# Causal mask of an attention kernel: zeros set by GpSimd on the probabilities instead of a mask added by TensorE to the scores

## The diff under test

The mask matmul of the 128 diagonal tiles and the tile `maskb` are gone. GpSimd sets to zero, in place, the part of the probabilities above the diagonal, with one `affine_select` of 128x128 for each diagonal tile, two for each unit that has them. The selects of unit u wait until ScalarE has drained its scores, and PV(u) waits for them through a new semaphore `g_sel`. In GpSimd's list they stand behind the rotation of the last query block (`rotate(3)`) and behind the negation of `nbg_t`, which waits for two small loads (`d_gla`), and ahead of the loads `zg0` and `zg1`.

```diff
+    def n_diag(u):
+        return sum(1 for p, c, hh, k in UN[:u + 1] if k >= 2 * c)
...
         rotate(3)
         e.wait_ge(d_gla, 32)
         engine.tensor_scalar(out=nbg_t, in0=nbg_t, scalar1=-1.0, scalar2=None, op0=ALU.mult).then_inc(g_gcon, 1)
+        for u, (p, c, hh, k2) in enumerate(UN):
+            if k2 >= 2 * c:
+                e.wait_ge(*drained(("S", u)))
+                for m in range(2):
+                    n0 = 128 * (2 * k2 + m - 4 * c)
+                    blk = PT[u % NPT][:, m, n0:n0 + 128]
+                    engine.affine_select(out=blk, in_=blk, pattern=[[1, 128]], compare_op=ALU.is_ge, fill=0.0, base=0, channel_multiplier=-1).then_inc(g_sel, 1)
         load_slot("zg0")
         load_slot("zg1")
...
-                    mm = engine.matmul(bank(b + m)[:, n0:512], ..., start=True, stop=(j < 0))
-                    if j >= 0:
-                        mm = engine.matmul(bank(b + m)[:, n0:n0 + 128], lhsT=ident_b, rhs=maskb, start=False, stop=True)
+                    mm = engine.matmul(bank(b + m)[:, n0:512], ..., start=True, stop=True)
                 last_of(st, mm)
             elif st[0] == "PV":
                 evacuated(("S", u))
+                if n_diag(u) > n_diag(u - 1):
+                    e.wait_ge(g_sel, 2 * n_diag(u))
...
-        TS(out=maskb, in0=iota_i, scalar1=0, scalar2=-30000.0, op0=ALU.is_lt, op1=ALU.mult).then_inc(v_const, 1)
```

More of the change, by code:

```diff
@@ L267, in build_program @@
     ones_b = A.tile(BF16, 128)
-    maskb = A.tile(BF16, 128)
     mask01 = A.tile(BF16, 128)
@@ L448, in build_program @@
     wsm = r3(slots[1][:, 2048:3072], 8)
-    g_const, v_const, g_vones, g_gcon = sem("g_const"), sem("v_const"), sem("g_vones"), sem("g_gcon")
+    g_const, v_const, g_vones, g_gcon, g_sel = sem("g_const"), sem("v_const"), sem("g_vones"), sem("g_gcon"), sem("g_sel")
     d_xs = [sem(f"d_xs{i}") for i in range(NXB)]
@@ L804, in pe_program @@
                         e.wait_ge(d_k1, 32)
-                    mm = engine.matmul(bank(b + m)[:, n0:512], lhsT=Kall[0:96, i, kt * 128:(kt + 1) * 128], rhs=Qall[0:96, i, c * 512 + n0:(c + 1) * 512], start=True, stop=(j < 0))
-                    if j >= 0:
-                        mm = engine.matmul(bank(b + m)[:, n0:n0 + 128], lhsT=ident_b, rhs=maskb, start=False, stop=True)
+                    mm = engine.matmul(bank(b + m)[:, n0:512], lhsT=Kall[0:96, i, kt * 128:(kt + 1) * 128], rhs=Qall[0:96, i, c * 512 + n0:(c + 1) * 512], start=True, stop=True)
                 last_of(st, mm)
@@ L951, in act_program @@
             engine.activation(out=rep[idx].rearrange("p (t h f) -> p t h f", t=NT, h=8), in_=src, func=AF.Sin).then_inc(a_sin, 1)
-        e.wait_ge(v_const, 4)
+        e.wait_ge(v_const, 3)
         e.wait_ge(g_const, 23)
```

## The computation

```python
def mla_attention(q, k, v):
    scale = MLA_QK ** -0.5
    def block(args):
        i, qi = args
        s = jnp.einsum('bqhd,bkhd->bhqk', qi, k) * scale
        qpos = i * Q_BLOCK + jnp.arange(Q_BLOCK)
        s = jnp.where(kpos[None, :] <= qpos[:, None], s, -jnp.inf)
        p = jax.nn.softmax(s, axis=-1)
        return jnp.einsum('bhqk,bkhd->bqhd', p.astype(v.dtype), v)
```

## Where the time went without the edit

| | us |
|---|---|
| time before, median of 3 runs | 836.08 (835.92 to 836.44) |
| time of the profiled execution | 838.29 |
| span of its slowest core | 836.7 |
| spans of all cores | 829.6 to 836.7 |
| TensorE busy | 740.1 (88%) |
| ScalarE busy | 448.1 (54%) |
| VectorE busy | 406.7 (49%) |
| GpSimd busy | 111.6 (13%) |

### One profiled run, no edit

The page is one execution under the profiler, slowest core; times in us unless marked ns, Lnnn a source line. Parts: engine busy times, 40 slices in busy tenths (PEclk is TensorE's granted clock), DMA queues, the critical chain, the costliest instruction groups (busy, mean ns, idle before and its releaser), DMA issues.

```text
span 836.7 us, 12488 instructions; the slowest of 8 cores (829.6 to 836.7 us)
## 1 busy us (share of the span) xinstructions
PE 740.1 (88%) x3888; PEld 357.1 (43%) x3888; DVE 406.7 (49%) x646; ACT 448.1 (54%) x814; POOL 111.6 (13%) x146
## 2 busy tenths in 40 slices
PE   1487886798989999999998888789999999999996
PEld 0334433344444444443335554444444444444442
DVE  5478765435434322156655666652222243333666
ACT  4567546678877888856666566542222211111443
POOL 3063332000000000000001222220600050000000
PEclk9789899999999999999999999999999999999998
DMA  9932707000000000060041000039641200000486
GB/s 170 203 108 86 108 13 125 1 1 14 1 14 1 1 2 1 1 101 0 1 65 38 1 1 2 1 55 211 107 77 31 41 10 1 1 1 1 157 292 256
DMA packets 31391, 48.10 MB, mean 57 GB/s; under 512 B 6608, under 2 KB 23888, under 8 KB 31328
## 3 DMA queue, kind: packets, MB, share of 16 engines
q0 software_dynamic: 22000, 19.47, 16.3%
q1 hardware_dynamic: 9328, 27.84, 10.9%
HBM read 56.80 MB, written 8.39 MB: 78 GB/s over the span
## 4 chain that ended last, share of the span: by engine, by line
PE 70%; DVE 9%; ACT 8%; issue 8%; DMA 3%; POOL 1%; DVEq 1%; ACTq 0%; POOLq 0%
PE psum L922 13%; PE psum L805 7%; PE psum L932 7%; PE psum L917 7%; PE psum L835 7%; PE psum L742 6%; PE psum L823 5%; PE psum L851 3%; PE psum L911 3%; PE psum L709 3%; DMA arena<-w_ukv 2%; PE psum L842 2%; DVE arena L1317 2%; ACT arena L1006 2%; PE psum L882 1%
## 5 line engine op out<-in xcount | busy, mean ns | idle before, releaser
L1006 ACT ACTIVATE arena<-psum 128x1024 bf16<-128x1024 f32 (+1 forms) x160 | 146.8, 934 | 47.6 <-PE psum L805 30.7
L1096 ACT ACTIVATE arena<-psum 128x512 f32<-128x512 f32 x64 | 38.2, 597 | 156.7 <-PE psum L922 156.7
L922 PE MATMUL psum<-arena 128*128 128x512 bf16 x512 | 121.0, 379 | 0.0
L805 PE MATMUL psum<-arena 96*128 96x512 bf16 (+1 forms) x320 | 90.3, 351 | 7.4 <-ACT arena L1006 6.7
L851 PE MATMUL psum<-arena 128*128 128x512 bf16 x384 | 90.1, 383 | 1.3 <-ACT arena L1062 1.3
L823 PE MATMUL psum<-arena 128*128 128x512 bf16 (+1 forms) x320 | 85.9, 350 | 0.0
L742 PE MATMUL psum<-arena 128*128 128x512 bf16 x256 | 74.9, 382 | 2.6 <-DVE arena L1176 2.5
L922 PEld LDWEIGHTS psum<-arena 128*128 128x128 bf16 x512 | 50.1, 98 | 60.4
L1246 DVE TENSOR_TENSOR arena<-psum,arena 64x512 bf16<-64x512 f32 x32 | 22.0, 689 | 88.6 <-ACT arena L1022 88.5
L917 PE MATMUL psum<-arena 128*128 128x512 bf16 x256 | 60.5, 379 | 0.0
L835 PE MATMUL psum<-arena 128*128 128x512 bf16 x256 | 58.2, 380 | 0.0
(11 more groups left out here) (146 smaller groups left out, 1139.6 us busy)
## 6 DMA issues: line engine op xcount, KB each, us to landing
arena<-x SPq DMA_DIRECT2D x32, 512.0 KB, 6.4
arena<-w_in POOLq DMA_DIRECT2D x11, 1024.0 KB, 11.3
out<-arena SPq DMA_DIRECT2D x16, 512.0 KB, 4.2
arena<-w_proj_gla POOLq DMA_DIRECT2D x2, 1024.0 KB, 15.8
arena<-w_out POOLq DMA_DIRECT2D x2, 1024.0 KB, 10.6
arena<-w_proj_mla POOLq DMA_DIRECT2D x1, 1024.0 KB, 12.7
arena<-w_in POOLq DMA_DIRECT2D x3, 256.0 KB, 16.8
arena<-arena SPq DMA_DIRECT2D x12, 64.0 KB, 2.4
```

What stands on the lines that cost most here:

```text
L805: mm = engine.matmul(bank(b + m)[:, n0:512], lhsT=Kall[0:96, i, kt * 128:(kt + 1) * 128], rhs=Qall[0:96, i, c * 512 + n0:(c + 1) * 512], s ...
L922: mm = engine.matmul(bank(b), lhsT=wg[:, kc, cols], rhs=hT[:, kc, sl], start=(kc == 0), stop=(kc == 7))
L1006: engine.activation(out=PT[u % NPT][:, :, n0:512], in_=bank2(b)[:, :, n0:512], func=AF.Exp, scale=SCALE).then_inc(B.drained[b], 1)
L1096: engine.activation(out=yt[n % 2], in_=bank(b), func=AF.Tanh, scale=0.5).then_inc(B.drained[b], 1)
```

## Timing with the edit

The kernel now needs 2.2% more time.

The kernel after takes 853.72 us (median, 852.74 to 855.71) against 836.0 us before. The ratio of the means is 1.0219, 95% interval 1.0192 to 1.0247. It is slower by about 18 us, and inside the predicted range. The times here leave out the executions in which the cores of one die had a lower granted clock than the others and the time was some per cent longer; the kernel after had one such among its four (913.44 us), and with it the median is 854.72 us.

A forecast was written before the change was run, and what follows sets the result against it. The prediction took the attention to be bound by TensorE's list. Its terms, 15.7 (late start) - 5 (mask matmuls) + 2 (select waits) + 1 (lower clock), were summed to about +13 us, so 849 us, range 843 to 856.

The forecast's parts named there:

- The late start: Start of the attention: PV(0) waits for the first select behind nbg_t's negation, about 143.5 instead of 127.75 us; 15.7 us lost.
- The way to the other side: Attention start: small loads land by 131 us, start costs about 4 us, masks save 7 us; 833 us; chance of faster 0.04.
- No later wait gave it back: After PV(0): TensorE's later work stands behind it and later idle times come again, so nearly all 15.7 us stay lost.
- The lower clock: TensorE after the long idle time at the attention's start: it may be granted a lower clock, 1 us.
- The mask matmuls: Diagonal tiles on TensorE: 128 mask matmuls of about 0.06 us are about 7 us; 5 counted, as ScalarE's Exp limits next.
- Waits for the selects: Steady part of the attention, right after the end of a block: PV waits for two selects between Exp and PV, 2 us.

## Afterwards

### Why the prediction was right: one late start, and a saving that the selects eat in part

**The main cause.** Nearly the whole loss is one wait at the start of the attention. GpSimd takes its list in order, and the change put the first select (the operation that zeroes a tile of probabilities above the diagonal) behind an unrelated operation, a negation that waits for small loads. On the slowest core TensorE stood idle for 15.31 us before the first product of probabilities and values. With this wait alone put into the kernel before (mask matmuls kept, no selects) the time was 853.3 us, 1.0217 of before; the full change gave 1.0219.

**The late start: forecast 15.7 us, right.** The mean over the cores of the first such product moved from 122.5 to 137.8 us, by 15.3 us. The forecast came from two rows of the profile before: when GpSimd ended the negation (142.57 us) and when that product ran (127.75 us). The way to the other side, loads that land early, didn't happen: the negation that waits for them started at 142.96 us, against 142.35 us before, on the slowest core of each. Moving the negation behind the selects cut the wait to 5.08 us and the time to 842.1 us (1.0070); moving the first selects also ahead of the rotation cut it to 0.25 us and the time to 834.4 us (0.9963).

**No later wait gave it back: right.** With the wait alone, the attention from its first to its last product took 230.7 us, against 229.4 us before, in the mean of the cores: it grew, and absorbed nothing.

**The lower clock: forecast 1 us, undersized.** After the idle time the granted clock on the slowest core was 0.50 and 0.56 for nearly 10 us, most of it the lower level of 1.2 GHz. The Trainium skill (TensorE: Matmul & The Clock Gate, section "What's actually happening") states that an idle TensorE runs at 1.2 GHz until it has been busy for some time; the trace agrees, with 0.50 after the idle time against 1.00 in the same part before. From the first product to the fifth it took 9.49 us after (143.94 to 153.43) and 7.73 us before (127.75 to 135.48), 1.8 us more. The fifth product before:

```profile
135.48 0.59 PE L823 MATMUL psum<-arena 128*128 128x512 bf16 x2
```

From the first product to the last it took 228.1 us after, and 226.0 us with the first selects moved ahead, so 2.1 us in the mean of the cores; the wait alone lengthened this stage by 1.3 us. Not all of the 2.1 us is shown to come from the late start. Some 34 to 41 us after the first product five cores had a further stretch at the lower clock after the change, and one with the first selects moved ahead. With no mask and no select at all five cores had it as well, so it also comes without a late start, and whether the late start makes it more frequent is open. Cores without it took 226.0 to 227.7 us after and 225.5 to 225.8 us with the first selects moved ahead.

**The mask matmuls: forecast 5 of 7 us, about right.** With no mask at all the attention took 224.7 instead of 229.4 us, 4.7 us less (3.7 to 6.1 us by core), and the kernel 831.6 us, 0.9931 of before. A mask matmul held TensorE for 0.06 us from its start to the next; 128 of them at that figure are 7.7 us rather than the forecast's 7. The Trainium skill (TensorE: Matmul & The Clock Gate, section "Back-to-back issue gap") gives N/2.4 + 2.5 ns at full clock for the isolated gap, from which 128 columns come to 56 ns as an estimate, and about 81 ns in a stream of weight loads and matmuls. These rows are such a stream, and their 0.06 us agrees with the first figure and not with the second.

**Waits for the selects: forecast 2 us, right in size, but not where it was expected.** With the first selects moved ahead the attention took 226.0 us, with no mask 224.7 us: 1.3 us in the mean. On the cores without the further stretch at the lower clock it is 225.5 to 225.8 against 223.3 to 224.1 us, about 2 us. With selects of 16 columns the one such core took 223.8 us, which points to the length of the selects. One select takes 0.29 us, not the 0.4 us of the estimate. The forecast put the cost into TensorE's waits right behind the end of a block. Behind the first wait the profile of the kernel after has only two idle times of TensorE for a select, 0.5 us in all, on each of the eight cores: one behind the end of a block, and one before the last product (0.28 us). The first of them on core 0, where two selects stand between an Exp and its product:

```profile
315.71 1.48 ACT L1017 ACTIVATE arena<-psum 128x1024 bf16<-128x1024 f32 x2
...
316.84 1.02 POOL L638 TENSOR_SCALAR_AFFINE_SELECT arena<-arena 128x128 bf16<-128x128 bf16 x4 [1.57 <-ACT arena L1017]
...
317.63 0.54 PE L834 MATMUL psum<-arena 128*128 128x512 bf16 x2 [0.18 <-POOL arena L638]
```

The first Exp of the pair lets the selects start at 316.84, and the product follows at 317.63 after an idle 0.18 us. (The row shows four selects, two for each of the two units.) Where the rest of the 2 us is lost isn't shown. It isn't in a slower Exp: the mean Exp took 935 ns after and 934 ns before.

**Where the sum fell short: 13 us forecast, about 18 us measured.** The forecast's own terms (15.7, -5, 2 and 1) add up to 13.7 us. The stages of the profiled executions, as means over the cores, add up to 15.1 us: +15.3 us ahead of the first product, -1.3 us in the attention (229.4 to 228.1) and +1.1 us behind it (479.8 to 480.9); the mean of the spans says the same (831.6 to 846.8). The +1.1 us was not forecast. It lies in the linear attention, where core 0 takes 149.2 us instead of 148.0 from the first to the last start of its projections. It isn't the late start by itself, since with the wait alone this part took 479.8 us as before; its cause stays open.

The remaining 2.4 us of these two executions are in the metric: it is the slowest core, which lay 5.1 us above the mean of the cores before and 7.4 us after. This distance varies from run to run: 1.8 to 6.7 us in the 26 runs of the kernel before beside the experiments, 5.6 to 7.4 us in the three runs of the kernel after, and 3.4 to 8.7 us with the wait alone. So the wait doesn't widen it each time, and whether the change does is open with three runs. That the time came out inside the range is thus in part luck: the term that decides was right, and the range was wide enough for the undersized clock, the 1.1 us and the metric.

### What to carry to other kernels

Work given to an idle engine stands in that engine's order. Before moving it, read in the trace what that engine waits for just ahead of the place, and when that ends compared with the first user of the result; here an engine with 13% busy time was 15 us late once. Place the operation by its first use, and put waits for data that is needed much later behind it. A saving on the critical engine of 4.7 us was real, but it counted only after the place was mended, and then the kernel gained 0.4%.

Before a difference of 1 or 2 us in a stage is read as the cost of an edit, sort the cores by their granted clock: here cores of one kernel differed by some 2 us.

### What the runs showed of the hardware that was not expected

A select of 128x128 bf16 in place takes 292 ns on GpSimd and one of 128x16 takes 198 ns; the 112 columns between them cost 94 ns, 0.84 ns each, so by these two rows about 185 ns don't depend on the columns. The Trainium skill (GPSIMD Engine Reference, section "Elementwise — side-by-side cycle accounting") states 1.03 cycles for an element in loops that the ports limit. At the 1.2 GHz that the Trainium skill (Trainium Kernel Development and Optimization, section "NeuronCore Architecture") gives for GpSimd, that is an estimate of 0.86 ns. The two rows come close to it; whether a select is such a loop no run here shows.

The granted clock fell to 0.50 after an idle time of 5.08 us as after 15.31 us. On the slowest core of each kernel it stayed near that (0.50 to 0.56) for nearly 10 us, on two other cores of each for some 5 us. So the shorter wait bought back the wait itself and little of the clock: the attention took 227.5 us against 228.1 us.

The lower clock also came back without any long wait. In the kernel with no mask five cores had it 34 to 41 us after the first product (0.76 in that window, against 1.00), and they took 225.1 to 225.7 us for the attention where the others took 223.3 to 224.1 us.
